# Layer 0 of a hybrid decoder step: prompt attention in pairs of heads with values stationary, sample parts in another order with five page buffers, index evacuations on two engines

**Profile.** The page is one execution under the profiler, slowest core; times in us unless marked ns, Lnnn a source line. Parts: engine busy times, 40 slices in busy tenths (PEclk is TensorE's granted clock), DMA queues, the critical chain, the costliest instruction groups (busy, mean ns, idle before and its releaser), DMA issues.

```text
span 1795.3 us, 28047 instructions
## 1 busy us (share of the span) xinstructions
PE 1662.3 (93%) x11875; PEld 1527.8 (85%) x11875; DVE 545.3 (30%) x1030; ACT 534.8 (30%) x681; POOL 548.1 (31%) x203
## 2 busy tenths in 40 slices
PE   6789976999999999999988889999998999999996
PEld 6667744667999999999987887777998999999996
DVE  4057655343221100011124674123623011001013
ACT  4333422221243322222335323111324332222232
POOL 4222252001344343333353441000333443333330
PEclk8899988578999999999988988565998999999998
DMA  5431242000222223321312200015222322233221
GB/s 144 147 118 48 86 153 93 24 1 24 70 67 74 88 71 99 94 84 53 111 52 69 70 25 25 1 36 187 71 77 65 94 70 71 93 94 93 67 73 50
DMA packets 117076, 136.12 MB, mean 76 GB/s; under 512 B 5960, under 2 KB 111834, under 8 KB 114945
## 3 DMA queue, kind: packets, MB, share of 16 engines
q1 hardware_dynamic: 113189, 114.04, 20.4%
q0 software_dynamic: 3456, 20.97, 3.3%
q10 hardware_dynamic: 356, 0.03, 0.0%
HBM read 127.14 MB, written 7.94 MB: 75 GB/s over the span
## 4 chain that ended last, share of the span: by engine, by line
PE 87%; DVE 4%; ACT 4%; issue 2%; DMA 2%; POOL 1%; SPq 0%; DVEq 0%; ACTq 0%; POOLq 0%
PE PS L1750 63%; PE PS L2068 2%; PE PS L2033 2%; PE PS L2260 2%; PE PS L2258 2%; PE PS L2297 2%; PE PS L1885 1%; PE PS L2004 1%; PE PS L2276 1%; PE PS L2292 1%; PE PS L2046 1%; PE PS L2239 1%; PE PS L2226 1%; PE PS L1778 1%; PE PS L1973 1%
## 5 line engine op out<-in xcount | busy, mean ns | idle before, releaser
L1750 PE MATMUL PS<-HHI,WHI 128*128 128x280 f32 x2304 | 647.0, 298 | 20.7 <-DVE HLO L1218 10.8
L630 POOL TENSOR_TENSOR WLO<-RAW,WHI 128x2048 fp32r<-128x2048 f32 (+2 forms) x89 | 366.0, 4112 | 899.7 <-ACT WHI L825 697.9
L1750 PE MATMUL PS<-HLO,WHI 128*128 128x280 f32 x2304 | 640.3, 295 | 0.0
L1750 PE MATMUL PS<-HHI,WLO 128*128 128x280 f32 x2304 | 488.8, 294 | 0.0
L1750 PEld LDWEIGHTS PS<-HHI,WHI 128*128 128x128 f32 x2304 | 441.9, 192 | 36.9 <-issue 26.1
L1750 PEld LDWEIGHTS PS<-HLO,WHI 128*128 128x128 f32 x2304 | 441.8, 192 | 0.0
L1750 PEld LDWEIGHTS PS<-HHI,WLO 128*128 128x128 f32 x2304 | 372.3, 191 | 0.0
L825 ACT ACTIVATE WHI<-RAW 128x2048 fp32r<-128x2048 f32 x87 | 166.2, 1910 | 149.6 <-PE PS L1750 146.9
L1750 PE MATMUL PS<-ALO,WHI 128*128 128x280 f32 x704 | 192.8, 291 | 0.0
L1750 PE MATMUL PS<-AHI,WHI 128*128 128x280 f32 x704 | 192.8, 291 | 0.0
L1538 DVE TENSOR_TENSOR AT<-PS,SG 128x560 f32<-128x560 f32 x44 | 32.6, 742 | 473.3 <-PE PS L1750 473.3
(11 more groups left out here) (312 smaller groups left out, 1725.5 us busy)
## 6 DMA issues: line engine op xcount, KB each, us to landing
RAW<-in_ffn_w_gate SPq DMA_DIRECT2D x22, 1024.0 KB, 5.3
RAW<-in_ffn_w_up SPq DMA_DIRECT2D x22, 1024.0 KB, 5.3
RAW<-in_ffn_w_down SPq DMA_DIRECT2D x16, 768.0 KB, 4.4
RAW<-in_w_in_odd SPq DMA_DIRECT2D x12, 1024.0 KB, 5.3
RAW<-in_ffn_w_down SPq DMA_DIRECT2D x16, 640.0 KB, 4.2
RAW<-in_w_in_even SPq DMA_DIRECT2D x7, 1024.0 KB, 7.1
RAW<-in_w_out_even SPq DMA_DIRECT2D x4, 1024.0 KB, 5.1
SIN<-in_state_gla SPq DMA_DIRECT2D x8, 512.0 KB, 4.0
```

Source lines behind the costliest of these rows:

```text
L630: pool.tensor_tensor(WLO[:, par, 0:kc, :], RAW[:, par, 0:kc, :], WHI[:, par, 0:kc, :].bitcast(F32), ALU.subtract).then_inc(lo_done, 1)
L1750: ins = pe.matmul(acc[a][:, half, 0:HALF], w[:, slot, k, c0:c0 + P], x[:, k0 + k, HALF * half:HALF * half + HALF], start=first and n == 0 ...
```

**Starting point.**

| | us |
|---|---|
| median of 3 runs (1783.05 to 1825.2) | 1788.98 |
| profiled execution | 1797.05 |
| its span, first to last instruction | 1795.3 |
| mean granted TensorE clock | 0.904 |
| PE, PEld, DVE, ACT, POOL busy | 1662.3, 1527.8, 545.3, 534.8, 548.1 |

**Computes.**

```python
def dsa_core(q, qi, wi, qpos, kidx, gather_kv, topk):
    s = jnp.einsum('bthd,bsd->bths', qi, kidx)               # 8 index heads, width 64
    score = jnp.einsum('bths,bth->bts', jax.nn.relu(s), wi)
    score = jnp.where(vis[None], score, -jnp.inf)
    _, idx = lax.top_k(score, topk)                          # 132 keys (prompt), 256 (sample)
    ...
    logits = jnp.einsum('btkgd,btjkd->btkgj', qg, k_sel) * (A_HEAD_DIM ** -0.5)
    p = jax.nn.softmax(logits, axis=-1)                      # 8 heads of width 64 on 2 key/value heads
    o = jnp.einsum('btkgj,btjkd->btkgd', p, v_sel)
```

**Change tried.** Four edits, all in layer 0. (1) Index stage: DVE takes the odd half of each `KIT` copy and the odd two of four Relu banks. (2) Slots: the scores of two heads, in row halves 0 to 63 and 64 to 127, are issued back to back in the even slot; in the block of 528 keys each slot does one piece for both heads. (3) Sample parts: another order, five page buffers (the two new ones lie over `WLO`, so they wait for the last input projection slab, and the first `WLO` of the output projection waits for the last sample values); the mask is written by DVE in another order, so that PE reads runs of 32 neighbours. (4) Prompt attention: 20 steps of two heads (the meta rows are the first four); logits of both heads back to back; the values are stationary (64 columns for each head, in column halves) and the turned weights move; ACT copies the odd head's transposes out, DVE the even one's; the result comes out as columns, and the reciprocal sums are spread over 64 columns and turned by four products (`spread`) and multiplied in.

```diff
-        SAMPLE_PARTS = [("turn", 0), ("turn", 1), ("logits", 0), ("turn", 2), ("turn", 3), ("logits", 2),
-                        ("mask", 0), ("turn", 4), ("turn", 5), ("softmax", 0), ("flip", 0), ("values", 0), ("values", 2), ("result", 0),
-                        ("logits", 4), ("turn", 6), ("turn", 7), ("logits", 6),
-                        ("mask", 1), ("softmax", 1), ("flip", 1), ("values", 4), ("values", 6), ("result", 1)]
+                        ("mask", 0), ("turn", 4), ("softmax", 0), ("turn", 5), ("logits", 4), ("turn", 6), ("turn", 7), ("logits", 6),
+                        ("mask", 1), ("flip", 0), ("softmax", 1), ("values", 0), ("values", 2), ("result", 0),
+                        ("flip", 1), ("values", 4), ("values", 6), ("result", 1)]
-SAMPLE_MAX, SAMPLE_SUM = (4, 10), (6, 12)
+SAMPLE_MAX, SAMPLE_SUM = (6, 11), (8, 13)
+        KNX = nc.alloc_sbuf_tensor_at("KNX", [P, 2, TOK, P], F32, offset=wlo_at)
...
+                if q == 3:
+                    pool.wait_ge(slab_used, 8)
-                if q >= 3:
+                if q >= 5:
...
+            pool.wait_ge(spv, DB)
             lo_at(out0, 0, 0)
...
+                    dve.tensor_copy(KIT[:, n % 2, 512:1024], PS[:, 5, :]).then_inc(kit_odd, 1)
...
+                    dve.tensor_scalar(key_order(u, 1), PS[:, 2 * u + 1, :].rearrange("p (j x) -> p j x", j=4), 0.0, None, ALU.max).then_inc(sr_odd, 1)
...
-                    dve.tensor_scalar(junk, nth, 0.5, NEG, ALU.is_lt, ALU.mult).then_inc(nmq_ready, 1)
+                    seeking(dve.tensor_scalar(NMQ[:, 0:512].rearrange("p (t s) -> p s t", t=TOK), nth[:, 0:512].rearrange("p (s t) -> p s t", t=TOK),
+                                              0.5, NEG, ALU.is_lt, ALU.mult))
...
-                        mask = NMS[:, 0:PAST].rearrange("p (s t) -> p t s", t=TOK)[:, 4 * c:4 * c + 4, :] if c < 4 else NMS[:, PAST:SKEYS]
+                        mask = NMS[:, 0:PAST].rearrange("p (q t s) -> p t q s", q=4, t=TOK)[:, 4 * c:4 * c + 4, :, :] if c < 4 else NMS[:, PAST:SKEYS]
...
+            def logits(p):
+                i, c = divmod(p, 4)
+                m, nk = rows_of(i), keys_of(i)
+                place_free("pair", p)
...
+                    for par in range(2):
+                        lo, keys = head(2 * c + par)
+                        bank = banks_of("pair", p)[par] if nk <= 512 else 2 * par + x
+                        out = PS[0:m, bank, 0:c1 - c0]
+                        pe.matmul(out, QT[lo:lo + 64, c, first_row(i):first_row(i) + m], keys[lo:lo + 64, c0:c1], start=True, stop=False)
...
+            def values(p):
...
+                pe.wait_ge(pt_dve, p + 1)
+                pe.wait_ge(pt_act, p + 1)
...
+                    for par in range(2):
+                        ins = pe.matmul(PS[64 * par:64 * par + 64, 7, AB * c:AB * c + m], KVR[0:kb, j, lo:lo + HD], PT[0:kb, p % 2, par, j, 0:m], start=j == 0, stop=j == i)
...
+            for kind, p in order:
+                if kind == "pooled":
+                    pooled(p)
+                    continue
+                if p + 1 < 4 * NAB:
+                    logits(p + 1)
+                if p:
+                    values(p - 1)
+                if p and p % 4 == 0:
+                    spread(p // 4 - 1)
+                flip(p)
```

More of the change, by code:

```diff
@@ L885, in _ @@
                     n = 4 * gi + b4
-                    for u in range(2):
+                    for u in range(1):
                         act.wait_ge(kit_tr, 2 * n + u + 1)
@@ new lines, in _ @@
+            row_max(0)
+            for kind, p in parts:
+                if kind == "pooled":
+                    dve.wait_ge(yhi, p + 1)
+                    dve.scalar_tensor_tensor(halved(HLO[:, 4 + p, :]), pooled_rows(p), COLS[:, COL_PS + p:COL_PS + p + 1],
+                                             halved(HHI[:, 4 + p, :].bitcast(F32)), ALU.mult, ALU.subtract).then_inc(ylo, 1)
+                    continue
+                if p + 1 < 4 * NAB:
+                    row_max(p + 1)
+                if p % 4 == 0 and p:
+                    mixed(p // 4 - 1)
+                flips_out(p)
+                if p % 4 == 3:
+                    spread(p // 4)
+                if p % 4 == 1 and p > 4:
+                    mixed_lo(p // 4 - 1)
@@ L2010, in _, with place_free @@
                     pe.transpose(PS[:, 5, P:2 * P], OSR[:, x, :], ident(P)).then_inc(so_tr, 1)
-            NST = (NAB - 1) * NH
             def head(h):
                 return 64 * (h % 2), KT if h // GRP == h % 2 else KX
-            def logits(n):
-                i, h = divmod(n, NH)
-                i += 1
-                nk = keys_of(i)
-                lo, keys = head(h)
-                if n >= 2:
-                    pe.wait_ge(exp_done, n if n == 3 * NH else n - 1)
-                if h == 0:
+            def place_free(kind, p):
+                x = order.index((kind, p))
+                back = 1 if kind == "pair" and p >= 4 * NAB - 4 else 2
+                for was, n in order[x - back:x - back + 1] if x >= back else ():
+                    if was == "pair":
+                        pe.wait_ge(exp_done, 2 * n + 2)
+                    else:
+                        pe.wait_ge(ylo, n + 1)
@@ new lines, in logits, with flip @@
+                for out, c0, c1 in outs:
+                    mask = NM[:, nm_at(i) + c0:nm_at(i) + c1] if i else NMZ[:, :]
+                    ins = pe.matmul(out, IDB[0:m, 0:m], mask, start=False, stop=True)
+                ins.then_inc(lg_ready, 1)
+            def flip(p):
+                i, c = divmod(p, 4)
+                m, b = rows_of(i), p % 2
+                pe.wait_ge(exp_done, 2 * p + 2)
+                for par in range(2):
+                    if p:
+                        pe.wait_ge(pt_act if par else pt_dve, p)
@@ L2102, in _ @@
-            ins.then_inc(z_pe, 1)
-            pe.wait_ge(z_dve, 4)
-            for h in range(NH):
-                kv = h // GRP
-                ins = pe.matmul(PS[0:META, 7, HD * h:HD * h + HD], PTZ[:, h, :], KVR[0:META, 0, P + HD * kv:P + HD * kv + HD], start=True, stop=True)
-            ins.then_inc(z_pe, 1)
-            for n in range(NST + 1):
-                if n + 1 < NST:
-                    logits(n + 1)
-                if n:
-                    values(n - 1)
-                if n < NST:
-                    flip(n)
-                if n % NH == 1:
-                    mixed(n // NH)
-                if n in Y_AT:
-                    pooled(Y_AT.index(n))
```

360 lines of the change are left out of this document (180 added, 180 removed).

**Predicted.** PE bounds the prompt attention, half its length at half clock, and waits in the sample parts. Gains of 8, 9, 30 and 39 sum to 86: 1797 - 86 = 1711 profiled, 1703 as median, range 1675 to 1748.

**Outcome.** The kernel now needs 4.2% less time.

The changed kernel takes 1712.12 us in the median of four runs (1699.77 to 1716.35); against the kernel before in the same job the ratio is 0.9575, 95% interval 0.9486 to 0.9664. Forecast were 1703, within 1675 to 1748: faster, as measured. The kernel before is the less steady of the two: 1783 to 1833 us over all its runs, at mean granted clocks of 0.915 down to 0.886; the ratios use its undisturbed runs, whose median is 1786 to 1794 us by job.

The account below looks back on a forecast made before the run.

Parts of the forecast that it names:

- Prompt attention, 39: Prompt attention: 89 us against 128.4, so 39 saved, with the clock low to the middle of the 272 block, then high.
- clock-low rival: Prompt attention: clock stays low to the end, stage 131 us, no gain there, total 1745; chance 0.17.
- clock-high one: Prompt attention: rival that the clock is high from the 144 block on, stage 76 us, total 1690; chance 0.14.
- Side by side: Slots and prompt: two heads on array halves cost about one; rival, they don't run so: 1743, chance 0.07.
- Serial hand-over: Prompt attention: rival that pairs hand over in series, values waiting for both copies, stage 189 us, total 1803; chance 0.04.
- Sample parts, 30: Sample parts: 30 us saved, ends 20 and 35, from page waits, mask, clock behind those waits, and order.
- Pages and their clock: Sample parts: five buffers remove page waits, 11.6 us, and values without the wait run faster, 5.4 us.
- Order: Sample parts: new order puts maxima and softmax beside turns and flips, about 4.3 us each, 8.6 saved.
- DVE's write: Sample parts: DVE's reordered mask write is two instructions more, between 0.2 and 1 us, taken as 0.6.
- floor of 62: Sample parts: DVE's 16 rounds and two maxima need 62 us, PE 70, so DVE does not take the gain back.
- Slots, 9: Slots: pairing heads saves 12.3 us by columns, 11.4 by DVE's idle 0.70 us per slot; 9 taken, ends 4 and 12.
- Index, 8: Index evacuations: split Relus 3.6 us, `KIT` copies 2, less 1.2 GHz time 2; sum 8, ends 4 and 12.

Follow-up runs that it names:

- e9: The changed kernel with nothing edited, four more runs: 1709.22 us, ratio 0.9539 to the kernel before.
- e6: The changed kernel with the sample mask in key order again, written by DVE in one instruction: 1716.41 us, ratio 0.957 to the kernel before.
- e8: The changed kernel with all index evacuations (Relus and `KIT` copies) on ACT again: 1718.03 us, ratio 0.9569 to the kernel before.
- e5: The changed kernel with three page buffers instead of five: 1728.25 us, ratio 0.9629 to the kernel before.
- e10: The changed kernel with its pooled products after pairs 10, 11, 12 and 13 instead of 8, 9, 12 and 13: 1712.94 us.
- e2: The changed kernel with the two heads of a prompt pair one after the other in logits and values: 1769.16 us, ratio 0.9915 to the kernel before.
- e11: The changed kernel with the old order of the sample parts, five buffers and reordered mask kept: 1722.95 us, ratio 0.9612 to the kernel before.
- e1: The changed kernel with the prompt attention of the kernel before: 1741.97 us, ratio 0.9731 to the kernel before.
- e3: The changed kernel with its four pooled products after pairs 4 to 7 (block of 144 keys): 1702.64 us, ratio 0.952 to the kernel before.
- e7: The changed kernel with each slot doing only its own head's score: 1720.0 us, ratio 0.9579 to the kernel before.
- e12: The changed kernel with pooled products after pairs 3 to 6, second sample result's columns later, new keys' mask written first: 1699.77 us, ratio 0.9475 to the kernel before.
- e4: The changed kernel with its four pooled products after pairs 0 to 3 (the meta rows): 1713.25 us, ratio 0.9577 to the kernel before.

**Why the prediction was right.**

**The sum.** 86 was forecast for the touched stages, 75 came, and 10 from code that the change leaves alone. In the profiled execution's terms the forecast was 1711 and the trace has 1713.5; that these agree so well is luck, since without the 10 us it would have been 1723. The 1703 came from taking off 8.1 us for a median of three runs, 1788.98. That start was a fair one: the medians given above are 1786 to 1794. 1788.98 less the 75 that came is 1714, beside the measured 1712, so the 9 us between forecast and measurement come from the 11 us that the terms had too much, nearly all of them in index, slots and sample parts.

**Prompt attention, 39 against 38.1.** The total came out, the blocks did not. With spreads, block changes and pooled products dealt out as the sum has them, it gives 6, 14.6, 22.5, 18.8 and 27.4 us for the meta rows and the four blocks; 4.2, 12.8, 21.8, 21.6 and 29.0 came. The first three were 4.3 us too dear, the last two 4.4 too cheap, and these cancel. In no term were PE's waits of 1.65 and 1.69 us for evacuations of pooled products and the second fall of the clock. The unit prices were off both ways: at 2.4 GHz a pair of value passes took 0.155 us, not 0.115, a transpose 0.136, not 0.165. The clock was taken as low to the middle of the 272 block, then high. In the first profile it rose at 302, in the middle of that block (289.8 to 311.6), but fell again from 309 to 319; in e9 it rose at 293, near the block's start, and stayed. The unedited prompt code took 80.6 (e9), 83.9 to 84.1 (e6 to e8), 89.3 and 90.6 us (first profile, e5), so its gain is 37 to 47 us by the run, and 39 against 38.1 is partly luck. The clock-low rival would have had 131 us, the clock-high one 76, and no run of the unedited code had either. On transposes the sample parts of the changed kernel say more than the earlier trace rows, where other products filled PE up to the first of them: from 199.91 on PE did 32 of them and nothing else, and the clock rose from 0.50 to 1.00 among them.

```profile
199.91 6.34 PE L2025 MATMUL PS<-CA,KN 128*128 128x128 f32 x32 [1.08 <-issue]
```

```profile
199.91:203.20 3.29, 3.29 (x15) 2.91 (x16) 3.29 (x12) 1.51 (x3) 3.10 (x3) 0.50 0.80 310
203.40:206.00 2.60, 2.48 (x18) 1.67 (x16) 2.60 (x10) 2.24 (x5) 2.44 (x3) 1.00 0.85 275
```

By the Trainium skill (TensorE: Matmul & The Clock Gate, Part 4) transposes don't count as PE's busy time in the same way, and the high level doesn't engage for them. The trace disagrees for these f32 transposes. In the prompt nothing isolates them: in e10 the clock rose at 300.9, behind 3.3 us of spread products and transposes (297.50 to 300.8), but also behind 24 us of all the other products.

**Side by side.** Its rival fell: e2 prices it at 52 us, a part of it the clock's, and 1.24 against 2.38 us is the row. What the prediction gave as the reason for the price of the values before, a 128x128 load ahead of every 64 columns, is not shown: in turn, passes with half of that load and twice the columns took the same 0.15 us each. The Trainium skill (TensorEngine Tiling, Key Properties) says that a change of tiling mode drains the engine; such changes stand in every pair here, and two heads still take about one's time; what a drain costs no run isolates.

**Serial hand-over, the slower rival.** PE waits 3.3 us for two evacuations of pooled products, 2.2 in the last two pairs, 1.5 for the first Exp and 3.3 at the end: 10 of 89 us, and no hand-over in the 144 block.

**Sample parts, 30 against 27.2.** Pages and their clock: 17 forecast, 19 by e5. Order: 8.6 forecast, 9 by e11, 4.7 of it in this stage. Mask: 3.84 to 1.05, 5.6 for two, 4.8 forecast. Undone one by one they come to more than 27.2, since each also costs clock (0.87 in e5, 0.84 in e6). What was mis-sized is DVE's write: 0.6 more was forecast, it is 2.6 more (3.0 instead of 0.44). Of these, 1.1 us reach PE, as its wait ahead of the first transpose (199.91), which the cut counts to the slots. Where the clock was high (e1, e3, e10), the stage took 71.0 us with DVE busy for 66.2: the floor of 62 was 4 too low, and DVE is now almost the bound. By the Trainium skill (SBUF — State Buffer, Specifications) an access that leaves a line of 16 bytes pays each time; the trace agrees, 1.28 us for 512 elements written 64 bytes apart, 0.44 for 544 written in order (e6), though no run separates this from other reasons for a slower write.

**Slots, 9 against 5.4.** PE's work fell by 9.4 us (104.6 to 95.2), the size forecast. The step that failed is the floor: DVE's idle 0.70 us in an ordinary slot were taken as the room in all of them, but the waits for the bisection rose from 4.9 to 8.0 us, nearly all in the three slots in which GpSimd's split holds up DVE (e7). Another 1.1 us is the wait behind DVE's mask write; runs with a shorter write lack it, and their slots are about 1.2 us shorter at the same mean clock (e6 104.0 against 105.3, e12 107.1 against 108.3 in e3). PE's 9.4 would have been more at the clock of before: the first block had 0.79 instead of 0.91 and took 22.9 us against 22.8, where e8, at 0.90, has 21.4.

**Index, 8 against 4.3,** at the lower end. The Relus gave their 3.4 of 3.6. The `KIT` copies were mis-sized: 2 forecast, 0.3 measured (e8), as PE waits for the last half's copy either way. The clock's 2 us: the mean rose from 0.81 to 0.84 only, under 1 us.

**What to carry to other kernels.**

Two products that use half of the array each are worth issuing back to back, even in groups of two or four passes; look for the engine whose results PE then waits for, and for what holds that engine up: here this takes a third of PE's saving back. Where a stage is short of a buffer, count which page the third and fifth load wait for before changing an order: order and buffers removed different waits. A forecast against one profiled execution should stay in its terms; a stretch whose clock differs from run to run moves the total by more than a whole term.

**What the runs showed of the hardware that was not expected.**

- A DVE write of 128x32 bfloat16 took 1.73 us while GpSimd ran its first pooling step (198.41 to 199.76) and ended with it; in e5, where GpSimd did nothing then, it took 0.18, and so it did in e12 ahead of that step. By the Trainium skill (SBUF — State Buffer, "SBUF: two separate sides") the two engines share a pair of ports that one of them holds for a whole instruction while the other blocks; the trace agrees, DVE's write ends 0.05 us after GpSimd's step. Its row starts 0.33 us ahead of that step, while GpSimd still issued a page's load. The steps of the bisection that end with GpSimd's splits (e7) fit too. The change moved that step there, since the fourth page now has a buffer and its load goes out earlier.
- The same prompt code had the granted clock at 0.50 for 17 us in one run (e9) and for 27 and 10 us in another (the first profile). In all of these it fell within or just behind the meta rows, after PE's wait of 1.5 us there; in e4 it did not rise for 24 us of full PE (290.3 to 314.6).
